# A hybrid diffusion trunk step: ScalarE's tanh as a step of its own, VectorE's gate drain between maxima and probabilities, inner reciprocals over two chains

### Which function is being tuned?

```python
def token_mixing(h, lp, l, ctx_cache):
    proj = h @ lp['w_in']                      # q, k, v of three attentions, hyena inputs, gate_in
    ...
    a_o = neighbourhood_attention(...)         # NA
    b_o = window_attention(..., sink)          # SWA
    d_o = diff_attention(..., lam)             # DF: softmax 1 - lam * softmax 2
    d_o = rmsnorm(d_o, lp['diff_subln']) * (1.0 - lam_init)
    c_o = hyena(hy_in, lp)
    branches = (from_heads(a_o), from_heads(b_o), c_o, from_heads(d_o))
    gates = jax.nn.sigmoid(gate_in.reshape(B, L, N_BRANCH, D_MODEL))
    merged = gates[:, :, 0] * (branches[0] @ lp['w_branch'][0])
    for i in range(1, N_BRANCH):
        merged = merged + gates[:, :, i] * (branches[i] @ lp['w_branch'][i])
    return merged @ lp['w_out'], ctx_out
```

### What was edited?

The plan gets a new step `tanh` at the end of a fused tile, which ScalarE takes in place of `gate`. The list of held drains is now also put out right behind `scores`, ahead of `probs`. In the last DF units, of the three reciprocals of the first block's inner norm one stays behind the probabilities of unit 4, and two, with the product behind the third, go behind those of unit 5. No arithmetic changes.

```diff
@@ -220,9 +220,9 @@
         if kind == DF:
             out += [4.0, ("probs", kind, w)]
             if w == 4:
-                out += [("subinv", 0, b) for b in range(TB)]
+                out.append(("subinv", 0, 0))
             if w == 5:
-                out.append(("subout", 0))
+                out += [("subinv", 0, b) for b in range(1, TB)] + [("subout", 0)]
             out += [0.5, ("turn", kind, w)]
@@ -268,11 +268,12 @@
         chain = s[0] == "scores" or chain and s[0] != "probs"
-        if s[0] == "probs":
+        if s[0] in ("scores", "probs"):
             flush(gates)
         if s[0] == "probs" or s[0] in ("proj", "out") and s[-1] == 1 and not chain:
             flush(fed)
         if s[0] == "fused" and s[-1] == PARTS - 1:
+            out.append(("tanh", *s[1:]))
             gates.append(("gate", *s[1:]))
@@ -504,7 +505,7 @@
-            return tiles[("fused" if step[0] == "gate" else step[0], *step[1:-1])]
+            return tiles[("fused" if step[0] in ("gate", "tanh") else step[0], *step[1:-1])]
@@ -742,7 +743,7 @@
-                    elif kind == "gate":
+                    elif kind == "tanh":
                         at, n = p.n0 + tile_of(step), step[2]
 
                         act.wait_ge(tile_done, at + 1)
```

### What did one profiled run look like?

How to read it: one execution, slowest core, us unless ns; L and a number is a source line. 1 busy time by engine, 2 the same in 40 slices (tenths; PEclk the granted TensorE clock), 3 DMA queues, 4 the chain that set the end, 5 groups by cost and what they waited for, 6 DMA issues and landing times.

```text
span 2007.6 us, 29072 instructions
## 1 busy us (share of the span) xinstructions
PE 1929.9 (96%) x11000; PEld 1856.8 (92%) x11000; DVE 1464.0 (73%) x2414; ACT 789.7 (39%) x1313; POOL 342.0 (17%) x295
## 2 busy tenths in 40 slices
PE   5999999899989999999999999989999899999998
PEld 5999998787879999999999999978878899999998
DVE  7888889658765468888888888875787545674544
ACT  3433236334452253232363333542445324433333
POOL 2301003220013221010131010322001222110002
PEclk9999999999999999999999999999999899999999
DMA  8676674332222345666565656432323233543332
GB/s 312 249 241 215 223 228 136 113 105 93 79 79 92 102 150 196 212 198 207 170 243 190 212 181 215 157 125 79 113 77 105 66 100 105 191 158 124 126 126 84
DMA packets 82832, 310.08 MB, mean 154 GB/s; under 512 B 9461, under 2 KB 10923, under 8 KB 81953
## 3 DMA queue, kind: packets, MB, share of 16 engines
q1 hardware_dynamic: 80064, 298.77, 45.0%
q0 software_dynamic: 2656, 9.85, 1.5%
HBM read 305.70 MB, written 2.88 MB: 154 GB/s over the span
## 4 chain that ended last, share of the span: by engine, by line
PE 84%; DVE 11%; ACT 3%; issue 2%; DMA 1%; SPq 0%; POOL 0%; DVEq 0%; ACTq 0%; POOLq 0%
PE bank L1459 48%; PE ps_att L1459 27%; PE ps_br L1459 2%; DVE lo L866 2%; ACT hi L613 1%; DVE areaG L1295 1%; PE ps_o L1726 1%; DVE tiny L1248 1%; PE ps_att L1708 1%; DVE areaO L986 1%; PE ps_att L1699 1%; DVE areaE L1279 1%; PE ps_att L1640 1%; DMA areaM<-w_ada 1%; ACT pr L797 1%
## 5 line engine op out<-in xcount | busy, mean ns | idle before, releaser
L613 ACT ACTIVATE hi<-raw 128x1024 fp32r<-128x1024 f32 (+1 forms) x396 | 431.4, 1092 | 599.0 <-PE bank L1459 333.0
L866 DVE TENSOR_TENSOR lo<-raw,hi 128x1024 fp32r<-128x1024 f32 (+1 forms) x396 | 533.1, 1348 | 92.3 <-ACT hi L613 91.6
L1459 PE MATMUL bank<-h_hi,hi 128*128 128x384 f32 (+1 forms) x1536 | 537.6, 350 | 20.8 <-POOL h_lo L1368 8.7
L1459 PE MATMUL bank<-h_lo,hi 128*128 128x384 f32 (+1 forms) x1536 | 521.5, 340 | 0.0
L1459 PE MATMUL bank<-h_hi,lo 128*128 128x384 f32 (+1 forms) x1536 | 521.3, 339 | 0.0
L1459 PEld LDWEIGHTS bank<-h_hi,hi 128*128 128x128 f32 x1536 | 293.2, 191 | 47.6 <-issue 29.8
L1459 PEld LDWEIGHTS bank<-h_lo,hi 128*128 128x128 f32 x1536 | 293.3, 191 | 1.0
L1459 PEld LDWEIGHTS bank<-h_hi,lo 128*128 128x128 f32 x1536 | 292.9, 191 | 0.0
L1345 POOL TENSOR_TENSOR g_lo<-areaF,g_hi 128x384 f32 x88 | 107.1, 1218 | 871.7 <-ACT g_hi L692 871.7
L1459 PE MATMUL ps_att<-h_hi,hi 128*128 128x386 f32 (+1 forms) x736 | 248.7, 338 | 1.2 <-DVE lo L866 1.2
L1459 PE MATMUL ps_att<-h_hi,lo 128*128 128x386 f32 (+1 forms) x736 | 248.3, 337 | 0.0
(11 more groups left out here) (256 smaller groups left out, 2633.1 us busy)
## 6 DMA issues: line engine op xcount, KB each, us to landing
raw<-w_main SPq DMA_DIRECT2D x332, 512.0 KB, 4.1
areaM<-w_ada SPq DMA_DIRECT2D x134, 512.0 KB, 3.4
raw<-w_fused SPq DMA_DIRECT2D x64, 640.0 KB, 3.9
areaG<-w_ada SPq DMA_DIRECT2D x7, 512.0 KB, 12.9
areaO<-c_rep SPq DMA_DIRECT2D x3, 1024.0 KB, 6.7
areaE<-bias POOLq DMA_DIRECT2D x2, 1024.0 KB, 6.1
x<-x_in SPq DMA_DIRECT2D x1, 1536.0 KB, 9.3
areaE<-w_ada SPq DMA_DIRECT2D x3, 512.0 KB, 15.4
```

The costliest lines, as they stand in the source:

```text
L613: act.activation(hi[:, slot, 0:width(base)], raw[:, slot, 0:width(base)], ACT.Copy).then_inc(hi_ready, 1)
L866: dve.tensor_tensor(lo[:, slot, 0:w], raw[:, slot, 0:w], hi[:, slot, 0:w].bitcast(F32), ALU.subtract).then_inc(lo_ready, 1)
L1459: last = pe.matmul(dst, wt[:, slot, w], ac[:, c, 0:cols], start=c == 0 and k == 0, stop=c == chunks - 1 and k == 2)
```

### How long did it take before?

| what | before |
|---|---|
| time, median of 3 | 2009.72 us (2009.2 to 2012.29) |
| the profiled execution | 2009.4 us |
| its span | 2007.6 us |
| granted TensorE clock, mean of the span | 0.988 |
| TensorE busy | 1929.9 us, 96% |
| VectorE busy | 1464.0 us, 73% |
| ScalarE busy | 789.7 us, 39% |
| GpSimd busy | 342.0 us, 17% |
| chain that ended last | PE 84%, DVE 11%, ACT 3% |

### Faster or slower?

About level: a run takes 0.47% less time than it did.

| what | before | after |
|---|---|---|
| time, median | 2010.42 us (5 runs) | 1999.48 us (5 runs, 1998.82 to 2002.33) |
| ratio to before, 95% interval | | 0.9953 [0.9942, 0.9963] |
| the profiled execution | 2009.4 us | 2002.33 us |
| its span | 2007.6 us | 2000.5 us |
| granted TensorE clock | 0.988 | 0.990 |

The medians differ by 10.9 us, and the ratio of 0.9953 is 9.4 us. One of the five executions of before took 2146.04 us; it stands far from the other four and is not in the ratio; why it was slow isn't known. The busy times are the same within 2 us, so what the change wins is nearly all waiting. The lines in the changed kernel are one higher than before.

The account below looks back on a forecast made before the run. The prediction took the kernel as TensorE-bound, with TensorE waiting for VectorE in the touched stretches; 1.3 + 4.1 - 0.5 = 4.9 us a layer, 9.8 us for both, gave about 2000 us, range 1994 to 2007 us.

Parts of the forecast that it names:

- 1.3 us for the window attention: Window attention: only VectorE's visible idle time before the low half, 0.26 us a unit, counted for five units: 1.3 us a layer.
- 4.1 us for the last differential unit: Last differential unit: TensorE's longest waits, 1.8 us for the drain and 2.3 us for the probabilities, removed: 4.1 us a layer.
- TensorE's waits of about 1 us: Window attention: an earlier drain removes them, but most should come back at another place, as VectorE has the same work.
- 1.8 us wait for the drain: Last differential unit: TensorE's wait for a drain whose tanh sits behind the exponentials, claimed removed, 1.8 us a layer.
- 2.3 us wait for the probabilities: Last differential unit: TensorE's longest wait for probabilities, claimed removed, 2.3 us a layer.
- The maxima, 2.6 us earlier: Last differential unit: with two reciprocals and the product moved, VectorE's maxima start about 2.6 us earlier.
- may hand back about 0.5 us: In front of the second block's inner norm: the moved work may give back about 0.5 us a layer.
- The rival named beforehand, 2018 us: All twelve units' transposes 0.55 us later, second inner norm 2.5 us late: 2018 us; slower by over 0.2% had chance 0.06.

### Why the predicted time was right, though several of its terms were not

**The main cause.** The kernel is faster because ScalarE's tanh stands at the end of its tile and VectorE's drain ahead of the probabilities, so that TensorE waits less for drains and, at the last differential unit, ran at full clock where it had run at half. With these two alone, and all reciprocals in their old place, the kernel took 1996.02 us against 2009.57 us, ratio 0.9939 [0.9926, 0.9953]: no less than the gain of the change, as far as the intervals tell (1999.48 against 2010.42 us, 0.9953 [0.9942, 0.9963]). The spread reciprocals alone gave 0.9988 [0.9979, 0.9997].

**The sum.** The prediction added 1.3 us for the window attention, 4.1 us for the last differential unit and took 0.5 us off for work given back: 4.9 us a layer, 2000 us. The time was 1999.48 us. In the traces the two stretches gave 3.8 and 3.4 us a layer, 7.2 us in all against the 9.8 us forecast, and the terms were not those: the first was too small by 1.6 us and the last by 3.0 us, with opposite signs. The median fell by 10.9 us, the ratio says 9.4 us, and what was won outside the stretches the prediction did not have. That the total came out is in good part luck.

**The window attention, mis-sized.** The prediction counted VectorE's 0.26 us of idle time in five units, 1.3 us a layer, and expected TensorE's waits of about 1 us to come back elsewhere, because VectorE was full. The stretch won 2.9 us a layer (50.65 to 47.76 us). A kernel with the early tanh alone won 1.3 us of it, which was the term's size. The rest, 1.6 us, is the drain's, and the prediction had it at nothing. It is not won within the units, which take 8.20 us with the drain moved and 8.21 us without. It is won behind the last one, where VectorE waits for TensorE's last values: TensorE's waits for drains in the stretch fell from 4.1 us to 2.7 us with the tanh alone and to 1.2 us with both, and VectorE's idle time ahead of the last output from 1.31 us with the tanh alone to none.

**The last differential unit, right in size and wrong in cause.** The prediction took the 1.8 us wait for the drain and the 2.3 us wait for the probabilities as gone through both parts together, 4.1 us a layer. With the drain and the tanh alone, the differential stretch shrank by 4.4 and 4.1 us (79.74 to 75.30, 79.36 to 75.26 us): no reciprocal had to move. But TensorE still waits 2.26 us for the probabilities in that kernel, so this wait's 2.3 us were not won by its going. In the first layer, from the last unit's maxima to its transposes it was 5.99 us instead of 8.01 us: 2.0 us, as the drain no longer waits 1.94 us for its tanh. From the transposes to ScalarE's squares of the values it was 3.82 us instead of 6.00 us, 2.2 us, and there the granted clock was 1.00 (589 to 595 us), where the kernel before had 0.50 in the same 6 us. In the second layer the two parts are 2.0 and 1.8 us. The prediction had no term for the clock.

How much the clock is worth there, and that the wait alone does not decide it, the six transposes behind this wait show. The rows are of the kernel before, of the kernel with the drain and the tanh alone, and of the kernel with the tanh alone, in its first and its second layer:

```profile
590.25 1.54 PE L1708 MATMUL ps_att<-kk,pr 128*128 128x128 f32 x6 [2.26 <-DVE pr L1268]
...
585.85 0.87 PE L1709 MATMUL ps_att<-kk,pr 128*128 128x128 f32 x6 [2.26 <-DVE pr L1269]
...
588.54 1.54 PE L1709 MATMUL ps_att<-kk,pr 128*128 128x128 f32 x6 [2.26 <-DVE pr L1269]
...
1561.76 0.87 PE L1709 MATMUL ps_att<-kk,pr 128*128 128x128 f32 x6 [2.26 <-DVE pr L1269]
```

The last two stand in one execution behind equal waits, and from them to the squares it was 5.35 and 3.82 us: one fall cost 1.5 us. So about half of this unit's 4.2 us came from something that the prediction didn't reckon with. The kernel before had the fall in both layers and the one with the drain and the tanh alone in neither, but whether the moved drain prevents it isn't shown.

**The maxima, 2.6 us earlier.** They came only 1.6 us earlier through the two moved reciprocals and the product (102.1 against 103.7 us behind the end of the neighbourhood attention). These take 2.55 us, but VectorE then waits 0.95 us for TensorE's scores.

**The step that failed: "may hand back about 0.5 us".** The prediction saw the moved reciprocals only as work ahead of the second inner norm. Beside the moved tanh and drain they gave back 3.5 us a layer: in the change the differential stretch takes 78.81 us against 75.30 us with the reciprocals together. Spread without the other two parts they won 1.0 and 0.6 us. The chain is in the trace. The cast of the normalised block needs the product behind the last reciprocal, and it stands in ScalarE's list ahead of the copies of the last transposes. ScalarE idles 4.40 us for it, and TensorE 3.79 us for the copies. What the spread wins earlier, transposes that start 1.6 us sooner than without it, is lost there and more: ScalarE's squares of the values stand 115.8 us behind the end of the neighbourhood attention against 113.5 us, so 2.3 us of the 3.5. The other 1.3 us come of a fall of the clock, told in the last section. When the cast was put behind the copies in the list, the 3.79 us went, 2.49 us came back at the next step, and the kernel took 1991.90 us, ratio 0.9914 [0.9900, 0.9927].

**The rival named beforehand, 2018 us, didn't happen.** It had every unit's transposes wait for a drain ahead of the probabilities, and the second inner norm late by 2.5 us. (It also took the 0.5 us of handed back work off twice; without that its sum is 2017 us.) The drain stands where VectorE waits for exponentials, 0.44 us in a differential unit that has no drain there, and TensorE's wait for probabilities fell from 5.1 to 1.4 us over both layers instead of growing.

The long part of the moved work is the reciprocals. One of 128x128 took 0.95 us, and the window mask's addition on 128x128 (in PSUM) 0.29 us, a third. The Trainium skill, "VectorE: DVE Perf Modes", section "First, the fixed hardware budget", says that a reciprocal runs as an iterative divide with a repeat count. The longer run of the reciprocal fits that, but no run here separates the divide from what else differs between the two.

### What carries over to other kernels?

When engines walk one list in order, moving work on one engine moves every instruction on the others that waits for it, and all that stands behind those: follow the consumer of what you move through its own queue. Here the two moved reciprocals were no more work for VectorE and cost 3.5 us a layer through a cast on ScalarE that stood ahead of more urgent copies. A change of several parts that comes out at the forecast time may still hold a part that loses: run the parts alone, and compare the distance between two marks of the trace, which told apart what the medians could not. Read the granted clock beside the marks: one fall of it moved them by 1.3 to 1.6 us here, about as much as a part of the change.

### What did the runs show of the hardware?

How much an idle time of TensorE costs depended on more than its length. The granted clock, in windows of the first layer (us, busy times of PE, PEld, DVE, ACT and POOL, PEclk, DMA share, GB/s), in the changed kernel:

```profile
588.00:591.00 3.00, 0.00 (x0) 0.00 (x0) 2.34 (x4) 0.74 (x2) 0.00 (x0) 1.00 0.67 213
591.00:594.00 3.00, 2.41 (x18) 2.17 (x18) 0.37 (x1) 2.01 (x5) 0.00 (x0) 0.79 0.02 8
594.00:597.00 3.00, 3.00 (x12) 1.45 (x11) 0.00 (x0) 1.73 (x3) 0.00 (x0) 0.64 0.00 0
```

and with the drain and the tanh alone:

```profile
588.00:591.00 3.00, 3.00 (x25) 2.32 (x25) 0.94 (x1) 1.31 (x3) 0.53 (x1) 1.00 0.69 218
591.00:594.00 3.00, 3.00 (x17) 2.40 (x16) 0.37 (x1) 2.97 (x4) 0.00 (x0) 1.00 0.01 3
```

After the idle time of 3.79 us the mean clock was 0.79 and 0.64 in two windows of 3 us: part of each ran at half clock, 1.2 GHz instead of 2.4. TensorE did 12 matmuls in the second. The four matmuls of the inner norm's sums stand there, and they are on the chain:

```profile
594.37 1.55 PE L1735 MATMUL ps_att<-areaE,kk 64*64 64x384 f32 x4
```

They took 0.86 us at full clock with the drain and the tanh alone. From ScalarE's squares to the end of the stretch it was 10.80 us in the change (592.51 to 603.31 us) and 9.53 us without the spread (589.67 to 599.20 us), the 1.3 us left over above. Shorter idle times were followed by a fall in some places and not in others. The clock fell to 0.50 between the last maxima and the last transposes, where TensorE idles 2.26 us, in both layers of the kernel before (there close behind another 1.80 us, and the idle time was 1.85 us in its second layer) and of the one with the spread alone, in only the first layer with the tanh alone, and in neither with the drain and the tanh alone. Behind 1.95 us ahead of the first block's sums it was 0.50 in both layers with the tanh alone, and 1.00 in the change and with the drain and the tanh alone. What decides it stays open. So a removed wait can give back more than its own length, and a new one can cost more. The Trainium skill, "TensorE: Matmul & The Clock Gate", section "What's actually happening", says that the array's clock has just these two levels and that recent activity releases the higher one; the rows agree: in steps of 1 us the stretches named here read 1.00 or 0.50, apart from the steps in which it changed, and each fall came during or behind idle time.

Such a fall also moves the time of parts that nobody changed. Between the first layer's differential attention and its last drain the kernel before took 101.7 us and the changed one 100.2 us. The clock was 0.83 from 610 to 616 us in the kernel before and 1.00 in the changed one. All six traces have this stretch twice. From the last low half of the differential attention to the low half of the hyena output it took 55.3 or 55.4 us in five of the twelve, with the clock at 0.50 for part of it (both layers before, the second of the change and of the drain and the tanh alone, the first of the tanh alone), and 53.8 us in the other seven, with the clock at 1.00. In the change the first layer had 53.75 us and the second 55.35 us, behind idle times of 1.86 and 1.90 us. So 1.6 us of a difference between two traces can be one fall of the clock, and a kernel can have it in one layer and not in the other.
